# Four norms of a two-block network: squares added in chunks on VectorE, one ones-product each

**Profile.** How to read it: one execution, slowest core, us unless ns; L and a number is a source line. 1 busy time by engine, 2 the same in 40 slices (tenths; PEclk the granted TensorE clock), 3 DMA queues, 4 the chain that set the end, 5 groups by cost and what they waited for, 6 DMA issues and landing times.

```text
span 3350.1 us, 57704 instructions
## 1 busy us (share of the span) xinstructions
PE 3260.8 (97%) x24954; PEld 2903.3 (87%) x24954; DVE 2111.9 (63%) x2814; ACT 583.3 (17%) x1146; POOL 265.8 (8%) x199
## 2 busy tenths in 40 slices
PE   6999999998999899999999999999999999999999
PEld 2488885656888889999899999999989998899988
DVE  3187675436777837565766666744468985379872
ACT  1011011233434321010100000000020133100150
POOL 0022230000001010000000000000007000061000
PEclk8999999998999999999999999999999999999999
DMA  8766775323333354454444444455444453444533
GB/s 353 299 255 220 260 286 194 127 75 104 86 77 76 90 196 164 164 182 160 146 166 171 167 163 175 163 185 181 176 151 154 164 196 117 145 170 152 201 114 138
DMA packets 147261, 566.61 MB, mean 169 GB/s; under 512 B 59121, under 2 KB 65041, under 8 KB 92161
## 3 DMA queue, kind: packets, MB, share of 16 engines
q1 hardware_dynamic: 107200, 454.60, 38.6%
q10 hardware_dynamic: 39856, 108.99, 9.1%
HBM read 543.38 MB, written 17.33 MB: 167 GB/s over the span
## 4 chain that ended last, share of the span: by engine, by line
PE 89%; DVE 6%; DMA 3%; ACT 2%; issue 1%; ACTq 0%; DVEq 0%; SPq 0%
PE ps L3063 15%; PE ps L3506 13%; PE ps L3128 8%; PE ps L2498 7%; PE ps L979 7%; PE ps L489 6%; PE ps L4092 5%; PE ps L2834 2%; PE ps L1957 2%; PE ps L635 2%; PE ps L1258 2%; DVE arena L3832 2%; PE ps L1264 2%; DMA ring<-in_weights 2%; PE ps L1252 1%; PE ps L4078 1%
## 5 line engine op out<-in xcount | busy, mean ns | idle before, releaser
L3506 PE MATMUL ps<-arena 128*128 128x128 f32 x2816 | 321.8, 275 | 0.0
L3506 PEld LDWEIGHTS ps<-arena 128*128 128x128 f32 x2816 | 318.0, 192 | 0.0
L3063 PE MATMUL ps<-arena 128*128 128x128 f32 x2560 | 292.4, 275 | 0.0
L3063 PEld LDWEIGHTS ps<-arena 128*128 128x128 f32 x2560 | 289.1, 192 | 0.0
L3506 PE MATMUL ps<-arena,ring 128*128 128x128 f32 x2112 | 243.7, 275 | 3.6 <-DVE arena L3563 3.6
L3506 PEld LDWEIGHTS ps<-arena,ring 128*128 128x128 f32 x2112 | 239.8, 192 | 5.1 <-DVE arena L3563 4.0
L3063 PE MATMUL ps<-arena,ring 128*128 128x128 f32 x1920 | 220.9, 275 | 0.0
L3063 PEld LDWEIGHTS ps<-arena,ring 128*128 128x128 f32 x1920 | 217.7, 192 | 0.1
L489 PE MATMUL ps<-arena,ring 128*128 128x256 f32 (+1 forms) x960 | 211.0, 380 | 1.5 <-ACT arena L3454 1.5
L858 DVE SCALAR_TENSOR_TENSOR arena<-arena,small 128x1024 f32<-128x1024 f32 x120 | 191.9, 1599 | 32.7 <-DMA arena<-in_ada_late 23.0
L489 PEld LDWEIGHTS ps<-arena,ring 128*128 128x128 f32 x960 | 181.7, 190 | 30.0 <-issue 3.2
(11 more groups left out here) (583 smaller groups left out, 5283.8 us busy)
## 6 DMA issues: line engine op xcount, KB each, us to landing
ring<-in_weights SPq DMA_DIRECT2D x402, 1024.0 KB, 4.8
arena<-in_ada_late ACTq DMA_DIRECT2D x128, 512.0 KB, 5.1
arena<-in_gates SPq DMA_DIRECT2D x56, 256.0 KB, 3.7
arena<-in_front ACTq DMA_DIRECT2D x8, 1024.0 KB, 13.1
arena<-in_x ACTq DMA_DIRECT2D x2, 2048.0 KB, 13.3
arena<-decays ACTq DMA_DIRECT2D x4, 1024.0 KB, 6.4
keep_g<-arena SPq DMA_DIRECT2D x14, 256.0 KB, 2.0
arena<-keep_h SPq DMA_DIRECT2D x3, 1024.0 KB, 8.6
```

The costliest lines, as they stand in the source:

```text
L3063: mm = M.matmul(o, w[:, k], x(k), start=(k == 0), stop=(k == HD - 1))
L3506: mm = M.matmul(o, w[:, n], x(n), start=(n == 0), stop=(n == HD - 1))
```

**Old kernel.**

- three runs: 3350.76, 3351.26, 3356.65 us; median 3351.26
- profiled execution: 3351.92 us, of it span 3350.1 us
- TensorE matmul: 3260.8 us busy, 97%
- TensorE weight load: 2903.3 us, 87%
- VectorE: 2111.9 us, 63%
- ScalarE: 583.3 us, 17%
- GpSimd: 265.8 us, 8%
- granted TensorE clock, mean: 0.984 of full

**Task.**

```python
def rms_norm(x, g, eps=EPS):                  # and rmsnorm, the same
    xf = x.astype(jnp.float32)
    y = xf * lax.rsqrt(jnp.mean(xf * xf, axis=-1, keepdims=True) + eps)
    return (y * g.astype(jnp.float32)).astype(x.dtype)

def layernorm(x, w, b):
    xf = x.astype(jnp.float32)
    mu = jnp.mean(xf, axis=-1, keepdims=True)
    var = jnp.mean(jnp.square(xf - mu), axis=-1, keepdims=True)
    y = (xf - mu) * lax.rsqrt(var + EPS)
    return (y * w.astype(jnp.float32) + b.astype(jnp.float32)).astype(x.dtype)
...
    ckv = rms_norm(p_mla[..., Q_LORA:Q_LORA + KV_LORA], P['mla_kv_norm'])   # first block, keys: 512 features
    cq = rms_norm(p_mla[..., :Q_LORA], P['mla_q_norm'])                     # first block, query: 512 features
...
    return rmsnorm(y * jax.nn.silu(z), norm_w)                              # second block, scan: 1024 features
...
    u = jax.nn.silu(layernorm(u, ln_w, ln_b))                               # second block, convolution branch: 512
```

```python
        s = jnp.einsum("bqhcd,bkhcd->bhcqk", q_blk, k, preferred_element_type=jnp.float32) * scale
        p = jax.nn.softmax(jnp.where(mask, s, -jnp.inf), axis=-1)
        w = p[:, :, 0] - lam * p[:, :, 1]
        return jnp.einsum("bhqk,bkhe->bqhe", w.astype(v.dtype), v)
```

**Modification.** Four sums of squares change form. The squares of all chunks are first added pairwise on VectorE (`fold`: halves onto halves until one chunk is left), and TensorE then does a single ones-product. A new semaphore line `gathered` runs from VectorE to TensorE.

Placement: the keys' fold stands behind 8 of the 20 late sums of its stretch; the query's fold behind the first of the last twelve; the variance's fold (`squares_folded`) in `work[14]`, ahead of `normed(0)`; the scan norm's fold behind `maxes(3)`. On TensorE the scan norm's product moves from behind piece 1 to behind `values(1)` and piece 3, into bank 2; on VectorE its scale moves behind `mix(2)`, on ScalarE its root moves behind the copy of piece 3.

The attention of heads 0 and 1 is drawn forward: the scores of head 0 run on TensorE ahead of the scan's first products, those of head 1 ahead of its seventh group; head 0's maxima stand at the start of `ssd_dve`, its exponentials at the start of `ssd_act`. Heads use other PSUM banks (`att_banks`), and `sa`, `wt`, `wT`, `oa` lie elsewhere.

```diff
-        squared, summed, scaled, rooted = (line(f"rms_{x}") for x in ("squared", "summed", "scaled", "rooted"))
+        squared, gathered, summed, scaled, rooted = (line(f"rms_{x}") for x in ("squared", "gathered", "summed", "scaled", "rooted"))
...
+            def fold(v):
+                v.wait_ge(squared.sem, squared.due(v, chunks // step))
+                n = chunks // 2
+                while n:
+                    V.tensor_tensor(sq[:, 0:n], sq[:, 0:n], sq[:, n:2 * n], ALU.add).then_inc(dve_step.sem, dve_step.up(v))
+                    v.wait_ge(dve_step.sem, dve_step.now(v))
+                    n //= 2
+                v.sem_inc(gathered.sem, gathered.up(v))
+
             def pe(p):
-                for c in range(chunks):
-                    if c % step == 0:
-                        p.wait_ge(squared.sem, squared.due(p))
-                    mm = M.matmul(ps[:, bank, 0:width], C('ones'), sq[:, c], start=(c == 0), stop=(c == chunks - 1))
-                mm.then_inc(summed.sem, summed.up(p))
+                p.wait_ge(gathered.sem, gathered.due(p))
+                M.matmul(ps[:, bank, 0:width], C('ones'), sq[:, 0], start=True, stop=True).then_inc(summed.sem, summed.up(p))
...
-            late_sums(v, done, done + RR_TILES)
+            late_sums(v, done, done + 8)
+            rms_k[3](v)
+            late_sums(v, done + 8, done + RR_TILES)
             rms_k[2](v, root=False)
...
-            late_sums(v, done + RR_TILES, LATE_WIN)
+            late_sums(v, done + RR_TILES, done + RR_TILES + 1)
+            rms_q[3](v)
+            late_sums(v, done + RR_TILES + 1, LATE_WIN)
             rms_q[2](v)
...
             def variance():
-                p.wait_ge(lx['sq'].sem, lx['sq'].due(p))
-                sums(6, csq)
+                p.wait_ge(lx['gathered'].sem, lx['gathered'].due(p))
+                M.matmul(ps[:, 6, 0:T], C('ones'), csq[:, 0], start=True, stop=True)
...
+            def squares_folded():
+                v.wait_ge(lx['sq'].sem, lx['sq'].due(v))
+                V.tensor_tensor(csq[:, 0:2], csq[:, 0:2], csq[:, 2:4], ALU.add).then_inc(dve_step.sem, dve_step.up(v))
+                v.wait_ge(dve_step.sem, dve_step.now(v))
+                V.tensor_tensor(csq[:, 0], csq[:, 0], csq[:, 1], ALU.add).then_inc(lx['gathered'].sem, lx['gathered'].up(v))
+
+            def behind_14():
+                squares_folded()
+                normed(0)
+
-            work = {12: centred, 14: lambda: normed(0), 16: lambda: normed(1), 17: layer_normed,
+            work = {12: centred, 14: behind_14, 16: lambda: normed(1), 17: layer_normed,
...
         def ssd_pe(p, l):
             p.wait_ge(m_quarters.sem, MPAIRS * (l + 1) - 1)
             for q in range(S_HEADS // 2):
                 if q % 4 == 0:
                     p.wait_ge(N['dmul'].sem, N['dmul'].due(p))
+                if q == 0:
+                    att_scores(p, 0)
+                if q == 6:
+                    p.wait_ge(m_quarters.sem, MPAIRS * (l + 1))
+                    att_scores(p, 1)
...
-            p.wait_ge(m_quarters.sem, MPAIRS * (l + 1))
...
-        rms_s = rms(ys, 8, T, 1024, sqs, rs_s, bank=7)
+        rms_s = rms(ys, 8, T, 1024, sqs, rs_s, bank=2)
...
         def ssd_act(a, l):
+            att_exps(a, 0)
             piece_copies(a, l, 0)
...
         def ssd_dve(v, l):
+            att_maxes(v, 0)
...
-            scores(0)
-            scores(1)
             p.wait_ge(y_read.sem, 4 * l + 1)
             piece(0)
             p.wait_ge(y_read.sem, 4 * l + 2)
             piece(1)
             p.wait_ge(N['y_out'].sem, N['y_out'].due(p))
-            rms_s[0](p)
             piece(2)
...
             values(1)
             piece(3)
+            rms_s[0](p)
             copied(2)
             piece(4)
...
             piece_copies(a, l, 1)
-            exps(0)
             exps(1)
-            rms_s[1](a, squares=False)
             turn(0)
             piece_copies(a, l, 2)
             turn(1)
             exps(2)
             exps(3)
-            piece_copies(a, l, 3, 4)
+            piece_copies(a, l, 3)
+            rms_s[1](a, squares=False)
+            piece_copies(a, l, 4)
...
-            maxes(0)
             maxes(1)
-            rms_s[2](v, root=False)
             mix(0)
             mix(1)
             maxes(2)
             maxes(3)
+            rms_s[3](v)
             outs(0)
             mix(2)
+            rms_s[2](v, root=False)
             outs(1)
             mix(3)
             rms_s[2](v, scale=False)
```

More of the change, by code:

```diff
@@ L537, in dve @@
                 v.wait_ge(dve_step.sem, dve_step.now(v))
-            return pe, act, dve
+            return pe, act, dve, fold
         hh = view(0, 2, DC, T)
@@ L3427, in build_program @@
         ctap, mean_c, rs_c = view(35328, T), view(35584, T), view(35840, T)
[L3428 to L3431, removed]
+        sa = view(40192, 2, 2, 384)
+        wt = view(41728, 2, 384)
+        wT = view(42496, 2, 384)
+        oa = view(37376, 4, T)
         rs_s = pj[:, 16]
@@ L3474, in norm2_dve @@
                     .then_inc(nb["hb"].sem, nb["hb"].up(v))
-        lx = {n: again(f"cfm_{n}") for n in ("centred", "sq", "var_in", "root", "norm", "silu")}
+        lx = {n: again(f"cfm_{n}") for n in ("centred", "sq", "gathered", "var_in", "root", "norm")}
         at = {n: again(f"att_{n}") for n in (
@@ L3987, in mix_dve, with att_banks, att_scores @@
                     weigh(v)
+        def att_banks(h):
+            return 2 - 2 * (h % 2)
+        def att_scores(p, h):
+            if h >= 2:
+                p.wait_ge(at['s_max'].sem, at['s_max'].due(p))
+            for c in range(2):
+                e = 64 * c
+                b = att_banks(h) + c
+                M.matmul(ps[:, b, 0:P], qk[e:e + 64, 4 + h, 0:P], qk[e:e + 64, h, 0:P], start=True, stop=True)
+                mm = M.matmul(ps[:, b, P:P + T], qk[e:e + 64, 4 + h, P:T], qk[e:e + 64, h, :], start=True, stop=True)
+            mm.then_inc(at['s_mm'].sem, at['s_mm'].up(p))
         def ssd_pe(p, l):
@@ L4014, in piece_copies, with att_exps @@
                 S.copy(dst, ps[:, PIECE_BANK[j], :]).then_inc(piece_in2.sem, 1)
-        rms_s = rms(ys, 8, T, 1024, sqs, rs_s, bank=7)
+        rms_s = rms(ys, 8, T, 1024, sqs, rs_s, bank=2)
+        def att_exps(a, h):
+            a.wait_ge(at['s_max'].sem, at['s_max'].due(a))
+            b = h % 2
+            for c in range(2):
+                for qt, (lo, hi) in enumerate(((0, P), (P, P + T))):
+                    n = 2 * c + qt
+                    ins = S.activation(sa[:, b, c, lo:hi], sa[:, b, c, lo:hi], ACT.Exp,
+                                       bias=small[:, 16 * b + 4 + n:16 * b + 5 + n], scale=1.0 / 8,
+                                       accum_out=small[:, 16 * b + 8 + n:16 * b + 9 + n])
+            ins.then_inc(at['s_exp'].sem, at['s_exp'].up(a))
         def ssd_act(a, l):
+            att_exps(a, 0)
             piece_copies(a, l, 0)
@@ L4038, in ssd_dve @@
             v.sem_inc(N['y_out'].sem, N['y_out'].up(v))
-        bo = Banks("out2")
+        bo = Banks("out2", again)
         end_full = again("end_full")
@@ L4046, in att_pe @@
         def att_pe(p, l):
[L4047 to L4055, removed]
+            scores = lambda h: att_scores(p, h)
             def turn_over(h):
@@ L4153, in att_act @@
         def att_act(a, l):
[L4154 to L4162, removed]
-                ins.then_inc(at['s_exp'].sem, at['s_exp'].up(a))
+            exps = lambda h: att_exps(a, h)
             def turn(h):
@@ L4198, in att_dve @@
             v.wait_ge(dve_step.sem, dve_step.now(v))
[L4199 to L4213 removed]
+            maxes = lambda h: att_maxes(v, h)
             def mix(h):
```

30 lines of the change are left out of this document (15 added, 15 removed).

**Effect.** Run time stayed within half a per cent, up by 0.19%.

The changed kernel took 3358.43 us (median of 20 runs, 3347.45 to 3365.12) against 3351.03 for the kernel before on the same chip (20 runs, 3344.68 to 3360.32): a ratio of 1.0019 [1.0011, 1.0027]. The forecast was 3354.6 in 3346 to 3361; the median lies inside the range, 3.8 us above the forecast, and just at the edge of what I called "no change". The profiled execution took 3358.36 (span 3356.6) against 3351.92 (span 3350.1), at a mean granted clock of 0.981 against 0.984.

A forecast was written before the change was run, and what follows sets the result against it. TensorE, busy for 97% of the span, was taken to bound the kernel. Window start +3.0, clock +2.9, variance −2.6 and scan 0 sum to +3.3 us: 3354.6 us for a median, in a range of 3346 to 3361.

The forecast's parts named there:

- What leaves TensorE: Ones-products of key, query, variance and scan norms: 12.5 us leave TensorE, 0.37% of the run, as a ceiling.
- The window, keys: Keys' fold among VectorE's late sums: delays VectorE by 2.7 us, bounds 2.0 to 5.5; 2.6 us leave TensorE.
- The window, query: Query's fold behind late sum 84: 1.2 us on VectorE, ready before TensorE needs it; 1.3 us leave TensorE.
- late_rows(2): Window's row products wait for all 96 late sums: TensorE stands 6.6 us, restarts 3.0 us later, bounds +2.3 to +5.8.
- The clock: Behind the stand at late_rows(2): granted clock falls to half, as after three earlier stands; +2.9 us, bounds 0 to 5.3.
- The variance: Layer norm's variance, both layers: fold ready just before TensorE asks; −1.3 us a layer, −2.6 in all, bounds −2.6 to 0.
- The scan: Scan norm, both layers: VectorE's chain sets the output tile; 0 us, bounds −3.0 to +0.7 a layer.
- A: Rival at late_rows(2): the wait comes, but the clock stays full or recovers at once; +0.4, 3351.7 us; chance 0.14.
- C: Rival: all of TensorE's saving is real, late sums done by 474.8; −12.5, 3338.8 us; chance 0.08.
- B: Rival: scan saving pays in full, as out_tiles doesn't wait for VectorE's chain; −6.0, 3348.6 us; chance 0.10.
- D: Rival in the window: keys' additions stretched, 5.5 us instead of 2.7; +8.5, 3359.8 us; chance 0.14.
- E: Rival at the variance: gathered is late by its saving; +2.6 on the forecast, 3357.2 us; chance 0.08.

The follow-up runs named there:

- e3: Changed kernel with the third group's row products one weight tile later on TensorE and its column products behind the last tile: 3346.82 us, ratio 0.9984.
- e6: Kernel before with the variance's fold and single product alone: 3346.52 us, ratio 0.9998.
- e10: Changed kernel without the keys' fold (four ones-products for the keys again), the query's fold kept: 3357.64 us, ratio 1.0014.
- e2: Changed kernel with twelve unused ones-products on TensorE just ahead of the third group's row products, filling the stand: 3346.04 us, ratio 0.9988.
- e12: Kernel before, unchanged, run once more for a second trace: 3351.08 us, ratio 0.9999.
- e7: Changed kernel with the scan norm's fold stopped at two chunks and two ones-products: 3355.81 us, ratio 1.0019.
- e9: Changed kernel with the third group's row products one tile later and the scan norm's fold stopped at four chunks: 3344.69 us, ratio 0.9987.
- e4: Changed kernel with the third group's row products one tile later and the scan norm's fold stopped at two chunks: 3344.43 us, ratio 0.9979.

**Why the prediction was right, point by point.**

- **What leaves TensorE** was right to the tenth; the ceiling of 12.5 us is real work. e3 brought 3.5 of the window's 3.9, e6 and all others 1.3 for each variance.
- **The window, keys.** The fold was put at 2.7 us; it measured 1.9, 0.1 below my lower bound. The mis-sized term is the charge for taking two places in a stretched stretch, 2 × 2.76 less 2 × 1.38: there is none, the additions cost their own price. GpSimd's timeline shows why. The end of its fourth shift, first in the kernel before, then in the change:

```profile
421.82 0.19 POOL L792 COPY arena<-arena 96x8 f32<-96x8 f32 x1
422.11 6.33 POOL L794 TENSOR_SCALAR arena<-arena 96x2048 f32<-96x2048 f32 x1
...
420.08 1.20 POOL L798 COPY arena<-arena 96x8 f32<-96x8 f32 x1
421.37 5.80 POOL L800 TENSOR_SCALAR arena<-arena 96x2048 f32<-96x2048 f32 x1
```

  The fold came just as GpSimd was between long operations. The small copy, 0.19 us before, took 1.20 and ended at 421.28, where the first addition ended (two in 420.00 to 421.94): here GpSimd waited for VectorE, in all eight traces with the keys' fold at this place (1.2 us each) and in none of the six without (0.19). The Trainium skill ("SBUF — State Buffer", who interferes with whom) has the two exclude each other for a whole instruction and the order of issue decide which one waits. This pair of rows agrees: VectorE's addition stood at 420.00, the copy at 420.08. What I took for a stretch that meets each VectorE instruction alike is a wait for GpSimd's long operations, and two more short instructions in a gap add nothing to it.
- **The window, query.** A shift of 1.2 was right (1.15), and so was the tie between VectorE and the squares, at which I looked too briefly: it holds only while the keys' fold makes TensorE early (e10).
- **`late_rows(2)`.** The mechanism held: a stand of 5.7 us for 6.6 said, a restart 1.9 us later for 3.0. Both are off by the keys' term; the 0.2 us between the last sum's end and TensorE's restart, which the prediction took as well, were 0.05.
- **The clock** was put at 2.9 and measured 2.8, 3.0 and 1.8 in three executions; e2 shows that it is the clock, since the same lateness without a stand costs nothing more. That it would fall was argued from "three of three stands" of one execution. At this stand it fell in five of five traces; but the wait near 735, one of the three, was passed at full clock by e10 (3.1 us) and e12 (1.3 us), so the three did not make a rule, and the hit of 2.9, a middle of two other places, is in part luck.
- **The variance**: −1.3 us a layer without a wait; room 0.5 us, as said.
- **The scan**: 0 as said, with two waits of 2.4 us together where the prediction had 3. e7 and e9 show that VectorE's chain sets it: what is taken off its additions brings the tile earlier by the same (0.46 us taken, 0.47 and 0.45 won in e7).
- **The sum.** By the local terms +2.1 us where the forecast had +3.3. The measured +5.4 [3.4, 7.3] of three comparisons holds the forecast, but partly for a reason that was in none of its steps: about 3 us more in the RWKV stage. That the forecast was 1.2 us too high in the window made the total look better than its parts: that much of the hit is luck.
- **The rivals.** A (clock stays full) is refuted by every trace of the change, C and B by the timelines, D by the keys' additions, E by the variance's missing wait.

**What to carry to other kernels.**

Before work is moved from a full engine to one with slack, look for the latest wait between the two, and count both shifts into its room: here 1.2 us of room met 3.9 us of TensorE's gain and 3.0 of VectorE's delay. The remedy is at the wait: asking for the same result one tile later turned +4.75 us into −3.5. The three kernels with that (e3, e4, e9) have a joint ratio of 0.9983 [0.9976, 0.9990], weighted as above (e3 and e4 share the runs of before, so the interval is somewhat wider), faster than the kernel before and than the change. And where VectorE's chain is what the next tile waits for, an addition lengthens the way by its own time, whatever it saves TensorE: of the folds run in the scan the one that stops at four chunks is best (tile at 36.5 us, 37.2 and 37.0 at two, 37.7 and 37.5 at one).

**What the runs showed of the hardware.**

- The same program spreads over 9 to 24 us from one execution to the next (before: 3344.68 to 3360.32 in 20 runs). Over the fourteen traces the RWKV stage differs by 22 us, and all that follows it by 6, local terms taken off. In that stage a wait may or may not bring the clock to half: 3.2 us at one place between two traces of the same kernel. A single span can't judge a change of 3 us here; timelines from a common start can, up to the first low clock (the row products start at 75.31 to 75.32 us in three traces of the change, the attention stage at 92.90 to 94.08).
- Where VectorE and GpSimd meet, either may be the one that waits: VectorE's late sums took up to 5.36 us beside long GpSimd operations, and a GpSimd copy of 0.19 us took 1.20 beside VectorE's first addition.
- Twelve products whose result nobody reads, put into a stand of 5.7 us, kept the clock at 1.00 behind it and saved 2.9 us (e2).
